# Output products by token tile, bf16 one-hots in the dispatch, and earlier expert weight splits in a two-layer decoder

**Trace summary.** One profiled execution on the slowest core, in us unless ns is written; L12 is line 12 of the kernel. 1 busy time (PEld: TensorE's weight loads), 2 busy tenths in 40 slices (PEclk: granted clock), 3 DMA queues, 4 the chain that ended last, 5 costly groups with the idle time before them and its releaser, 6 DMA issues.

```text
span 1490.8 us, 20456 instructions
## 1 busy us (share of the span) xinstructions
PE 1233.6 (83%) x7913; PEld 1035.7 (69%) x7913; DVE 904.9 (61%) x1490; ACT 586.1 (39%) x1068; POOL 199.9 (13%) x145
## 2 busy tenths in 40 slices
PE   3798997889599848999916999987999984899990
PEld 3676775556399747878705999965778974787870
DVE  3659979988532346777755322533875244577765
ACT  4431121034711316666723232344663041566650
POOL 1000000000000013556300000000000000365530
PEclk9889998899799968999955999998999996899995
DMA  8311200000060418999872011000004030799968
GB/s 284 86 31 29 57 29 29 1 0 1 15 226 2 170 18 289 383 369 367 285 305 104 29 44 36 22 1 1 1 1 184 29 156 19 276 378 388 372 234 338
DMA packets 90616, 208.23 MB, mean 140 GB/s; under 512 B 24693, under 2 KB 56439, under 8 KB 80536
## 3 DMA queue, kind: packets, MB, share of 16 engines
q1 hardware_dynamic: 57312, 158.35, 29.3%
q0 software_dynamic: 17856, 33.59, 6.1%
q10 hardware_dynamic: 15352, 14.98, 2.9%
HBM read 189.04 MB, written 49.28 MB: 160 GB/s over the span
## 4 chain that ended last, share of the span: by engine, by line
PE 70%; DVE 11%; DMA 9%; ACT 5%; issue 4%; SPq 0%; ACTq 0%; POOL 0%; DVEq 0%; POOLq 0%
PE PS L1353 8%; PE PS L1354 8%; PE PS L1355 8%; PE PS L1505 6%; PE PS L1493 3%; PE PS L1494 3%; PE PS L1495 3%; PE PS L1474 3%; PE PS L1564 3%; DMA ybuf<-ysb,idx 3%; DMA yg<-ybuf 3%; PE PS L1586 3%; PE PS L1330 3%; PE PS L1587 3%; PE PS L1588 3%
## 5 line engine op out<-in xcount | busy, mean ns | idle before, releaser
L1353 PE MATMUL PS<-whi,hth_a 128*128 128x256 f32 x768 | 217.8, 284 | 17.5 <-DVE htl_a L1263 12.6
L508 POOL DMA_INDIRECT xg<-hn,idx x62 | 64.2, 1036 | 1190.4 <-DVE idx L1103 1059.8
L1354 PE MATMUL PS<-wlo,hth_a 128*128 128x256 f32 x768 | 216.6, 282 | 0.0
L1355 PE MATMUL PS<-whi,htl_a 128*128 128x256 f32 x768 | 216.4, 282 | 0.0
L559 ACT ACTIVATE whi<-wraw 128x2048 fp32r<-128x2048 f32 (+1 forms) x81 | 153.0, 1893 | 145.3 <-DMA wraw<-in_moe_w_in 66.1
L912 DVE TENSOR_TENSOR wlo<-wraw,whi 128x2048 fp32r<-128x2048 f32 (+1 forms) x81 | 182.7, 2259 | 17.5 <-ACT whi L559 17.4
L1353 PEld LDWEIGHTS PS<-whi,hth_a 128*128 128x128 f32 x768 | 146.7, 191 | 19.1 <-DVE htl_a L1263 13.5
L1354 PEld LDWEIGHTS PS<-wlo,hth_a 128*128 128x128 f32 x768 | 146.6, 191 | 0.2 <-issue 0.2
L1355 PEld LDWEIGHTS PS<-whi,htl_a 128*128 128x128 f32 x768 | 146.7, 191 | 0.0
L1493 PE MATMUL PS<-whi,xth 128*128 128x256 f32 x496 | 145.7, 294 | 0.0
L1494 PE MATMUL PS<-wlo,xth 128*128 128x256 f32 x496 | 140.4, 283 | 0.0
(11 more groups left out here) (239 smaller groups left out, 2551.9 us busy)
## 6 DMA issues: line engine op xcount, KB each, us to landing
wraw<-in_moe_w_in SPq DMA_DIRECT2D x62, 1024.0 KB, 9.6
dn<-in_moe_w_down SPq DMA_DIRECT2D x32, 512.0 KB, 10.8
yg<-ybuf SPq DMA_DIRECT2D x16, 1024.0 KB, 11.8
hb<-in_moe_w_down SPq DMA_DIRECT2D x30, 512.0 KB, 10.9
X<-in_x SPq DMA_DIRECT2D x16, 512.0 KB, 10.5
hn<-hb ACTq DMA_DIRECT2D x16, 512.0 KB, 2.9
wraw<-in_w_in_a SPq DMA_DIRECT2D x12, 512.0 KB, 5.2
wraw<-in_w_mem_kv SPq DMA_DIRECT2D x4, 1024.0 KB, 8.6
```

The lines of the kernel that those rows point to most:

```text
L1353: pe.matmul(o, hi(k)[:, tok], whi(n)[:, ws], start=k == 0, stop=False)
L1354: pe.matmul(o, hi(k)[:, tok], wlo(n)[:, ws], start=False, stop=False)
L1355: ins = pe.matmul(o, lo(k)[:, tok], whi(n)[:, ws], start=False, stop=k == nk - 1)
```

**Starting point.**

| stretch or item | layer 0 | layer 1 |
|---|---|---|
| output projection, stretch read, us | 409.0 to 498.8 | 1130.0 to 1209.0 |
| TensorE busy in it, us | 85.73 | 71.87 |
| norm, transposes and router, stretch read, us | 498.8 to 527.0 | 1209.0 to 1237.0 |
| TensorE busy in it, us | 26.51 | 26.08 |
| dispatch, stretch read, us | 527.0 to 556.0 | 1237.0 to 1266.0 |
| first experts, stretch read, us | 556.0 to 572.0 | 1266.0 to 1282.0 |
| remaining experts, stretch read, us | 572.0 to 757.0 | 1282.0 to 1455.0 |
| DMA share in it | 0.90 | 0.90 |
| index operation on VectorE (L1103), us | 0.22 | |
| profiled execution, us | 1492.55, its span 1490.8 | |

**Reference program.**

```python
x = x + jnp.concatenate([mixed, mem_out], axis=-1) @ w_out
x = x + hier_moe(rms_norm(x, ffn_norm_g[l]), ...)

def hier_moe(h, rg_w, rg_b, re_w, re_b, w_in, w_down):
    ...
    group_logits = tf @ rg_w + rg_b
    g_onehot = jax.nn.one_hot(jnp.argmax(group_logits, axis=-1), N_GROUPS)
    g_gate = jnp.max(jax.nn.softmax(group_logits, axis=-1), axis=-1, keepdims=True)
    exp_logits = jnp.einsum("td,gde->tge", tf, re_w) + re_b
    sel_logits = jnp.einsum("tge,tg->te", exp_logits, g_onehot)
    top_v, top_i = lax.top_k(sel_logits, 2)
    top_w = jax.nn.softmax(top_v, axis=-1) * g_gate
    ...
    for g in range(N_GROUPS):
        a, u = jnp.split(jnp.einsum("td,edf->tef", t, w_in[g]), 2, axis=-1)
        act = jax.nn.silu(a) * u * gate[:, g, :, None]
        y = y + jnp.einsum("teh,ehd->td", act, w_down[g])
```

**Change tried.** The last two chunks of the output projection are interleaved by token tile, and each token tile gets its own square, reciprocal root, normalised rows, transposes and router product as soon as its row is complete. The one-hots and row numbers of the dispatch are bf16, the row number being split in two small numbers (one for the token tile, one for the row and choice in it) that are joined after the product; the row numbers are computed before the list of overflow experts. The high and low parts of the first expert chunks are made before and within the dispatch. In the expert loop ScalarE does silu ahead of the next weight split, and TensorE does the first hidden product ahead of the second tile's transposes. The router sums move to other PSUM banks. The hunks left out replace the calls.

```diff
--- before.py
+++ after.py
@@ -122,12 +122,14 @@
 JOB_LO = [sum(d for _, d in JOBS[:n + 1]) for n in range(len(JOBS))]
 
 
+WO_TAIL = [(2, 0), (2, 1)] + [x for t in range(TT) for x in ((3, t), (2, t + 2))[:2 if t + 2 < TT else 1]]
+_wo = lambda l: [(("wo", l, c, t), True) for c in range(2) for t in range(TT)] + [(("wo", l, c, t), True) for c, t in WO_TAIL]
 TILES = [(("mem", l, c, t), False) for l in range(2) for c in range(2) for t in range(MT)]
 TILES += [(("qm", 0, 0, t), False) for t in range(TT)]
-TILES += [(("wo", 0, c, t), True) for c in range(4) for t in range(TT)]
+TILES += _wo(0)
 TILES += [(("kv", 0, c, t), False) for c in (0, 2, 1, 3) for t in range(TT)]
 TILES += [(("qm", 1, 0, t), False) for t in range(TT)] + [(("qs", 1, c, t), False) for c in range(2) for t in range(TT)]
-TILES += [(("wo", 1, c, t), True) for c in range(4) for t in range(TT)]
+TILES += _wo(1)
 TILE = {k: n for n, (k, _) in enumerate(TILES)}
 TILE_CNT = [sum(TILES[m][1] == TILES[n][1] for m in range(n + 1)) for n in range(len(TILES))]
 
@@ -226,10 +228,11 @@
                    [("cin", [P, 2, T + CW - 1], F32), ("cv", [P, CT, T], F32)],
                    [("kT", [P, SH, T], F32), ("V", [P, TT, SW], F32)],
                    [("sgm", [P, 2, 2, P], F32), ("actm", [P, 2, 2, P], F32), ("rt", [P, 1408], F32),
-                    ("rT", [P, 2, KT, P], F32), ("avi", [P, NPAIR, 2, NTILE], F32), ("aoh", [P, NPAIR, NTILE], F32)],
+                    ("rT", [P, 2, KT, P], F32), ("avi", [P, NPAIR, 2, NTILE], BF16), ("aoh", [P, NPAIR, NTILE], BF16),
+                    ("square", [P, D], BF16)],
                    [("pad_e", [P, 6080], F32), ("wraw2", [P, 2048], F32)])
         X, gr = C["X"], E["gr"]
-        E["boh"] = E["rT"][:].rearrange("p a k n -> p (a k) n")
+        E["boh"] = E["rT"][:, 0].rearrange("p k n -> p (k n)").bitcast(BF16).rearrange("p (q n) -> p q n", n=P)
         C["pb1"] = C["hb2"][:, 0:D].rearrange("p (o n) -> p o n", o=1)
         C["pt1"] = C["hb2"][:, D:2 * D].rearrange("p (o n) -> p o n", o=1)
         PS = ctx.enter_context(nc.psum_tensor("PS", [P, 8, 512], F32))
@@ -498,9 +501,9 @@
             link(pool.tensor_copy(iota[:], iota_i))
             link(pool.iota(iota_i[:, 0:NEXP], pattern=[[-1, NEXP]], base=NEXP, channel_multiplier=0))
             link(pool.tensor_copy(desc[:], iota_i[:, 0:NEXP]))
-            link(pool.iota(iota_i[:, 0:NPAIR], pattern=[[0, TOPK], [P, TT]], base=-NOROW, channel_multiplier=1))
+            link(pool.iota(iota_i[:, 0:NPAIR], pattern=[[0, TOPK], [1, TT]], base=-NOROW // (TOPK * P), channel_multiplier=0))
             link(pool.tensor_copy(rows[:, 0, :], iota_i[:, 0:NPAIR]))
-            link(pool.iota(iota_i[:, 0:NPAIR], pattern=[[1, TOPK], [TOPK * P, TT]], base=-NOROW, channel_multiplier=TOPK))
+            link(pool.iota(iota_i[:, 0:NPAIR], pattern=[[1, TOPK], [0, TT]], base=0, channel_multiplier=TOPK))
             pool.tensor_copy(rows[:, 1, :], iota_i[:, 0:NPAIR]).then_inc(sem("consts"), 1)
 
             def moe(l):
@@ -654,10 +657,20 @@
             def logits_out(l, h):
 
                 act.wait_ge(sem("lg_ready"), l * TT + 4 * h + 4)
-                act.activation(logits_half(h), PS[0:20, 2 + h, :], ACT.Copy).then_inc(sem("lg_out"), 1)
+                act.activation(logits_half(h), PS[0:20, 6 + h, :], ACT.Copy).then_inc(sem("lg_out"), 1)
 
             def router_and_dispatch(l):
-                for t in range(TT):
+                for n in range(TT + 2):
+                    if n < TT:
+                        m = SQ_BASE[f"ffn{l}"] + n
+                        tile_out(act, ("wo", l, 3, n))
+                        act.wait_ge(sem("sq_ready"), m)
+                        act.activation(E["square"][:], X[:, n, :], ACT.Square, accum_out=ssqx[:, n:n + 1]).then_inc(sem("sq_ready"), 1)
+                    if n < 2:
+                        continue
+                    if n == TT:
+                        advance(CH["in", l, 0], 0)
+                    t = n - 2
                     act.wait_ge(h_ready, NT_BASE[f"ffn{l}"] + t + 1)
                     act.dma_start(hn[l][t * P:(t + 1) * P, :], hb[:, (t % 2) * D:(t % 2) * D + D]
                                   ).then_inc(sem(f"hn_stored{t % 2}"), 16)
@@ -669,9 +682,9 @@
                     if t == 5:
                         logits_out(l, 0)
                 logits_out(l, 1)
+                advance(CH["in", l, 0], 2)
                 act.wait_ge(sem("dg_ready"), l + 1)
                 act.activation(rt(*DG), rt(*DG), ACT.Exp).then_inc(sem("eg_ready"), 1)
-                advance(CH["in", l, 0], 0)
                 act.wait_ge(sem("dm_ready"), l + 1)
                 act.activation(rt(*DM), rt(*DM), ACT.Exp).then_inc(sem("em_ready"), 1)
                 if l == 0:
@@ -688,11 +701,11 @@
                         act.wait_ge(sem("at_ready"), l * NTILE + s)
                         act.activation(E["sgm"][:, (s - 1) % 2, 1, :], act_bank(s - 1), ACT.Copy).then_inc(sem("at_out"), 1)
                     if s < NTILE:
-                        advance(CH["in", l, s])
                         act.wait_ge(sem("hid_ready"), l * NTILE + s + 1)
                         if s >= 2:
                             act.wait_ge(sem("act_ready"), l * NTILE + s - 1)
                         act.activation(E["sgm"][:, s % 2, 0, :], PS[:, hid_bank(s), 0:HID], ACT.Silu).then_inc(sem("silu_ready"), 1)
+                        advance(CH["in", l, s])
                 y_out(l, NTILE - 1)
                 if l == 0:
                     advance(CH["in", l, NTILE - 1] + 1, 1)
@@ -1061,6 +1073,7 @@
                                   ).then_inc(sem("oh_ready"), 1)
                 dve.tensor_tensor(rt(*DM), m2, m1, ALU.subtract).then_inc(sem("dm_ready"), 1)
 
+                advance(CH["in", l, 0], 1)
                 dve.wait_ge(sem("cnwready"), l + 1)
                 before = PS[:, 3, 0:TT * NEXP].rearrange("p (t e) -> p t e", e=NEXP)
                 total = PS[:, 3, TT * NEXP:(TT + 1) * NEXP]
@@ -1094,14 +1107,19 @@
                     dve.tensor_tensor(avi[:, :, w, :], aoh, rows[:, w, :].unsqueeze(2).to_broadcast([P, NPAIR, NTILE]), ALU.mult)
                 dve.tensor_tensor(E["boh"], sbf.unsqueeze(2).to_broadcast([P, NPAIR, P]),
                                   iota[:].unsqueeze(1).to_broadcast([P, NPAIR, P]), ALU.is_equal).then_inc(sem("avi_in"), 1)
+                dve.wait_ge(sem("slots_ready"), l + 1)
+                pair = rt(288, 288 + NTILE)
+                link(dve.tensor_copy(pair, PS[:, 4, NTILE:2 * NTILE]))
+                link(dve.scalar_tensor_tensor(out=pair, in0=PS[:, 4, 0:NTILE], scalar=float(TOPK * P), in1=pair, op0=ALU.mult,
+                                              op1=ALU.add))
+                link(dve.tensor_scalar(idx[:, 1, :], pair, float(NOROW), None, ALU.add))
+                dve.tensor_single_scalar(idx[:, 0, :], idx[:, 1, :], 1, ALU.arith_shift_right).then_inc(sem("idx_ready"), 1)
                 link(dve.tensor_tensor(last, first, more, ALU.add))
                 link(dve.tensor_tensor(square[:, 0:NOVER, :], last.unsqueeze(1).to_broadcast([P, NOVER, NEXP]),
                                        iota[:, 0:NOVER].unsqueeze(2).to_broadcast([P, NOVER, NEXP]), ALU.is_le))
                 link(dve.tensor_reduce(slots[:, 0:NOVER], square[:, 0:NOVER, :], AX, ALU.add))
                 dve.tensor_scalar(grp[:, 0:NOVER], slots[:, 0:NOVER], float(NEXP - 1), None, ALU.min).then_inc(sem("grp_ready"), 1)
-                dve.wait_ge(sem("slots_ready"), l + 1)
-                dve.tensor_scalar(idx[:].rearrange("p w i -> p (w i)"), PS[:, 4, 0:2 * NTILE], float(NOROW), None, ALU.add
-                                  ).then_inc(sem("idx_ready"), 1)
+                advance(CH["in", l, 0], 2)
 
                 dve.wait_ge(sem("eg_ready"), l + 1)
                 link(dve.tensor_reduce(gg, rt(*DG, G), AX, ALU.add))
@@ -1152,16 +1169,40 @@
                                                  scalar=gw[:, 1, t - 1:t], in1=X[:, t - 1, :],
                                                  op0=ALU.mult, op1=ALU.add).then_inc(sem("x_sum"), 1)
 
-            def residual(l):
-                for c in range(4):
+            def residual_and_norm(l):
+
+                def add(c, t):
+                    key = ("wo", l, c, t)
+                    dve.wait_ge(pj_ready, TILE[key] + 1)
+                    if c == 0:
+                        dve.wait_ge(sem(f"x_in{t}"), 32 + 16 * l)
+                    xs = X[:, t, c * WC:(c + 1) * WC]
+                    dve.tensor_tensor(xs, xs, PS[:, 2 + TILE[key] % 4, 0:WC], ALU.add).then_inc(pj_v, 1)
+
+                def token_norm(t):
+                    name = f"ffn{l}"
+                    dve.wait_ge(sem("sq_ready"), SQ_BASE[name] + t + 1)
+                    rsqrt(rsx[:, t:t + 1], ssqx[:, t:t + 1], 1, D)
+                    if t == 0:
+                        dve.wait_ge(sem("gain_in"), 16 * GB[name])
+                        dve.wait_ge(xp_ready, JOB[HB_BEFORE[name]] + 1)
```

(82 more changed lines are left out.)

**Outcome.** The kernel now needs 0.92% less time.

The changed kernel takes 1479.43 us (median of seven runs, 1477.0 to 1481.64) against 1493.19 us for the kernel before in the same comparison. The ratio is 0.9908, with a 95% interval from 0.9889 to 0.9927: it is 0.9% faster, 13.8 us, where 25 were forecast. The profiled execution has a span of 1477.8 us.

A forecast was written before the change was run, and what follows sets the result against it. TensorE was taken to set the end where the change acts, by work, then by waiting in dependent steps. Savings of 6, 4.5 and 2 us made 12.5 a layer, 25 for both: 1466 us, range 1455 to 1478.

The forecast's parts named there:

- the output tail: Last output product to dispatch: transposes and router products moved between output tiles, 32.8 us becomes 26.5, minus 6 a layer.
- the dispatch: One-hot product in bf16 from 7.09 to 2.5 us, VectorE saves 0.5, three index operations cost 0.6: minus 4.5 a layer.
- the first experts: Two weight conversions after the second gather move into the router wait; 1.5 us given back for early loads: minus 2 a layer.
- The rival: Early weight loads delay all gathers, one more 14.29 us scatter stall per expert stage: 1494 us; no separate chance given.

The follow-up runs named there:

- the digits: The kernel before with the bf16 one-hots and split row numbers alone, the list of row numbers padded so nothing moves: 1480.74 us, ratio 0.9933.
- the tail alone: The kernel before with only the interleaved output products and the norm by token tile, no tensor moved: 1484.34 us, ratio 0.9949.

**Why the prediction was wrong.**

**The sum left out the matmuls that nobody touched; this is the main cause of the miss.** The forecast counted removed and added work in the output tail, the dispatch and the first experts, 25 us in all, and put everything else at no change, without a reason. Measured were 13.8 us. The full change also makes the small list of row numbers bf16, in a line that is not among the printed hunks. The list became 64 bytes a partition shorter, and all tensors allocated behind it moved by that, the weights of the large products (`hth`, `htl`) among them. The 256-column matmuls of the projections then start every 120.0 ns and no longer every 116.6 to 117.8, in code that is the same. With the list padded to its old size, and nothing else changed, the kernel took 1468.94 us instead of 1479.43, 10.5 us less, or 9.1 when each is set against the kernel before in its own comparison. Put into the kernel before alone, the shift cost 10 us (1501.85 against 1491.8). So the forecast of 1466 us fits the kernel without the shift. What a smaller list would move was not asked.

The Trainium skill, SBUF — State Buffer, section Operand start alignment, has an operand start at a multiple of its element size. All placements tried here keep to that, being multiples of 32 bytes, and ran, between 1491.8 and 1501.85 us for the same instructions: what is allowed and what is equally fast are two questions.

**That the forecast fits so well without the shift is in part luck.** With the list padded the gain was 22.9 us where 25 were forecast, but the dispatch gave more than its term and the tail less, and the two errors partly cancel.

**What made the kernel faster is above all the one-hot product of the dispatch in bf16.** The forecast gave the digits 4.5 us a layer; alone they brought 11.1 us in two layers, 5.5 each. The product was put at 2.5 us and takes 1.01, from 7.09. The half microsecond expected on VectorE for the shorter type did not come: its two products with the row numbers take 1.26 us in either type, and the large one-hot 2.28. The cost of three more index operations was right (0.86 us for four, 0.23 for the one before).

The Trainium skill, TensorE: Matmul & The Clock Gate, section Weight-path perf modes, has a faster weight load on for 128 weights of a type that is not fp32. The trace agrees as far as it goes: at a granted clock of 0.50 in both kernels, a weight load of this product lasts 333 ns in f32 and 130 in bf16, and as they overlap, 32 kept the loading busy for 6.90 us and 16 for 0.86. The halved number of instructions is a second part of the gain. The skill's Advanced Engine Details and Errata, section 2x-1p Requirements, asks for 16-bit types and a unit step in the innermost dimension. In the two bf16 products with the row numbers one input repeats the same number along it, and the trace shows no gain, 1.26 us both times. The large one-hot still reads f32. Neither was tried with the condition met.

**The tail was right in kind and mis-sized.** The forecast had 6 us a layer: 13.5 us of transposes and router products put ahead of the last tile, and 13 us left behind it, in place of 32.8 us. Ahead of it the tail alone put in 13.6 us in layer 0 (104.7 us from the first to the last output product against 91.1). From the last output product to the dispatch there stayed not 13 us but 16.3 (16.0 in the whole change). The 13 us, half of the busy time, had no wait in it. In the whole change TensorE was busy for 11.75 us of a stretch of 15.80 and idle for the rest: it waits three times 0.79 us for ScalarE to copy the transposes, and 1.30 us for VectorE, which waits for the slow store. Alone the tail brought 7.5 us, 3.7 a layer (2.8 and 4.5 by the stretches of its trace).

**The first experts came as forecast.** From the first gather issued to the first product back the stretch became 1.7 and 1.5 us shorter, and 2.2 and 2.3 with the list padded, where 2 was forecast. That part of the change (the early conversions and the new order in the expert loop) was not run alone. By difference the padded kernel's 22.9 us less the 11.1 and the 7.5 leave 4.3 us for it in both layers.

**The rival, one more scatter stall of 14 us in each expert stage, did not come.** The stage from first to last product back took 171.9 and 165.6 us, against 171.5 and 166.3. Smaller differences can't be read there, as it took 168.0 and 167.6 us in layer 0 of the kernels with the digits or the tail alone, whose expert code is that of before. The early weight loads did collide, but with the store of token tile 5, which landed after 8.78 us and not 3.0, and cost TensorE 1.30 us.

The table of stretches gives the same account. With the list padded the dispatch is 10.9 us shorter in the two layers together, the tail 7.3 and the first experts 4.5, which makes 22.7 of the 22.9 us measured. The moved tensors then took 9 to 10.5 us of it back.

**What to carry to other kernels.**

When a change resizes a small tensor, look at what is allocated behind it: if large matmul operands move, part of the time that is measured belongs to the new addresses. Compare the number of matmuls in several equal, fully busy windows of code that was not touched. If it differs at the same clock by more than it does within one run (two in 174 here), pad the tensor to its old size and time again before judging the change. And work moved behind a bottleneck engine costs its busy time plus the handovers between the engines, so the busy time is the least that can remain, not the likely rest.

**What the hardware showed that was not expected.**

The spacing of back-to-back matmuls with 128 weights and 256 columns in the projections depends on where the weights lie in SBUF, by steps of 32 bytes, while the streamed operand stays in its place: 116.7 or 117.8 ns in the place of the kernel before, 120.0 with the regions 64 bytes earlier, 118.3 with them 64 later, 120.0 with them 32 later, all at a granted clock of 1.00. The products of 512 columns, which stream the moved tensors, behave otherwise: 233.8 ns before and 227.5 with the regions 32 bytes later, a place that is slow for the 256-column ones. One f32 product of 62 columns as the dispatch has it costs 7.09 us in 16 steps of two instructions, and the same in bf16 1.01 in 16 of one, seven times less, both at a granted clock of 0.50.
